# Twelve slots for streamed weights in the place of ten, in one step of a hybrid decoder layer on eight cores

## The chip, the cores and the metric

The kernel runs on one Trainium2 chip, on 8 cores at once; every core takes its own 64 tokens of the prompt and its own decode sequence of 4 tokens, and all eight read the same weights. The metric is the device time in microseconds (us) of the slowest core.

## The reference

One layer of a decoder trunk, in fp32: an RMS norm, one input projection, a state-space branch (S5) and an attention branch side by side, a gated merge with an output projection, then a feed-forward network.

```python
def trunk_layer(x, ...):
    u, q, k, v, logf, gate_ssm, gate_att = project_inputs(x, norm_mix_g, w_in, b_f, q_norm_g, k_norm_g)
    y_ssm, h_re, h_im = s5_branch(u, h0_re, h0_im, ...)
    y_att = attn_fn(q, k, v, logf)
    merged = (jax.nn.sigmoid(gate_ssm) * (y_ssm @ w_br_ssm)
              + jax.nn.sigmoid(gate_att) * (y_att @ w_br_att))
    x = x + merged @ w_out
    xn = rms_norm(x, norm_ffn_g)
    x = x + (jax.nn.silu(xn @ w_ffn_gate) * (xn @ w_ffn_up)) @ w_ffn_down
    return x, k, v, logf, h_re, h_im
```

The model width is 2048, the prompt has 512 tokens, 8 heads of 128, the feed-forward width is 5632. Decode attention reads 16 pages of 128 past keys and 16 of past values per sequence from a paged cache.

## The kernel before

**Units.** Nearly all of the time goes into products of a core's 68 tokens (64 + 4) with weights that are read once. They are cut into 472 units of 128 partitions by 1024 fp32 numbers, 512 KB each. The DMA queue of SyncE (SP) issues one load for each unit, in order (`load`, L454). Each unit then goes through three engines: ScalarE (ACT) rounds it to `w_hi` (`hi_to`, L483), VectorE (DVE) takes the rest, `w_lo` = `w_raw` - `w_hi`, in the place of `w_raw` (`lo_to`, L498), and TensorE (PE) makes six matmuls of 512 columns (`product`: L508 and L509 with `w_hi`, L512 with `w_lo`). The last one raises the semaphore `weights_used` (`s_used`).

**The order of the units.** 0 to 47: the window stage (queries, keys, u; L522). 48 to 135: "the rest", 88 units (`REST_ORDER`): 27 units of gate weights, during which the prompt's scores, softmax and probabilities are made in 4 pairs of heads (`pair_at`), then gate units mixed with "x" units (a piece of the input itself, turned by PE at L1474 and weighed at L1490 to L1495) and "v" units (L1520). In the last 17 of the rest PE also scores the key pages (L1540). 136 to 143: the GLU of the state-space branch. 144 to 159: its branch product, `w_br_ssm`; in units 142 to 156 PE multiplies one page of values behind each unit (`decode_values`, L1621). 160 to 175: `w_br_att`. 176 to 207: `w_out`. 208 to 383: the gate and up weights of the feed-forward network (`U_FFN` = 208, `w_up`). 384 to 471: `w_down`.

**The ring.** `RAW_SLOTS` names which buffers `w_raw` a phase uses, and `RAW_PHASES` the unit at which it begins. The third phase begins at `U_REST` = 48 and has ten: 0 to 3 (always there), 10 to 13 (over the window's rounded input), 8 and 9 (over tables of the state-space branch). It runs to the end. `slots` gives each unit its buffer and the last unit before it in that buffer; `slot_free` (L449 on) makes the load wait until that unit is used, or, for the first unit in a buffer, for what lay there before. So the load of unit n waits for the use of unit n-10. All of it stands in one queue: a load that waits holds back the ones behind it. There are 4 buffers `w_hi` from `U_REST` on.

**What else lies there.** `prob` (2 x 512 numbers a partition, 4 KB) holds the prompt's probabilities; it is last read when PE turns the fourth pair of heads (L1450), whose copies ACT and DVE make (`pt_hi` L1131, `pt_lo` L633 with the semaphore `prompt_prob_lo`, `s_ptl`). `mask_p` and `sel_p` (2 KB each, at `o_bs`) are last read for that pair's scores. In the feed-forward stage `x2_lo` and `h_hi` lie over the place of `prob`.

**Pages.** GpSimd (POOL) gathers pages of the cache by its own DMA queue (L895). Six buffers hold pages of values: the gather of page p waits until PE has used page p-6.

Of the kernel before, what the change touches and what calls it, by code (L numbers as in the profile page):

```python
# [26 lines left out]
HEADS, D_SSM, D_FF = 8, 1024, 5632  # L27
# [51 lines left out]
def u_win(m):  # L79
    return PLACE["win", m]  # L80
# [39 lines left out]
U_REST = len(ORDER)  # L120
# [13 lines left out]
U_FFN = U_OUT + N_OUT * UD  # L134
# [3 lines left out]

RAW_SLOTS = (0, 1, 2, 3, 4, 5, 6, 7), (3, 0, 1, 2), (0, 1, 2, 3, 10, 11, 12, 13, 8, 9)
HI_SLOTS = (0, 1, 2, 3), (0, 1), (0, 1, 4, 5)  # L140
HS_STEP = 27
XO_STEP = 30
RAW_PHASES = u_win(HS_STEP), U_REST
HI_PHASES = u_win(XO_STEP) + 1, U_REST
# [71 lines left out]
def build(nc, a):  # L216
# [10 lines left out]
    class Area:  # L227
# [15 lines left out]
    SLOT = UNIT * 4  # L243
# [23 lines left out]
    o_bs = rest.o  # L267
# [47 lines left out]
    o_u = o_a + HEADS * T * 4  # L315
# [41 lines left out]
    o_ring_x = o_x + KD * T * 4  # L357
    o_past_ring = o_ring_x + KW * T * 4
    in_x = Area(o_x, o_ring_x)
    o_hi_x, in_x.o = in_x.o, in_x.o + 2 * SLOT  # L360
    gates_b = in_x("gates_b", [OWN, D_MODEL])
    prob = in_x("prob", [P, 2, SEQ])
    v_own = in_x("v_own", [P, HEADS, OWN])
# [60 lines left out]
    raw_at = [o_ring + i * SLOT for i in range(ring_r)] + [o_hs + i * SLOT for i in range(4)] \  # L424
        + [o_u, o_u + SLOT] + [o_ring_x + i * SLOT for i in range(4)]
    hi_at = [o_ring + (ring_r + i) * SLOT for i in range(ring_h)] + [o_xo, o_xo + SLOT, o_hi_x, o_hi_x + SLOT]
    w_raw = [at(f"w_raw{i}", [P, UNIT], F32, o) for i, o in enumerate(raw_at)]
    w_lo = [at(f"w_lo{i}", [P, UNIT], F32R, o) for i, o in enumerate(raw_at)]
    w_hi = [at(f"w_hi{i}", [P, UNIT], F32R, o) for i, o in enumerate(hi_at)]
    over_b, in_window = raw_at[8:10], raw_at[10:] + hi_at[4:]  # L430
    raw_slot, raw_before = slots(RAW_SLOTS, RAW_PHASES)
# [14 lines left out]
    def slot_free(eng, n, before, offset):  # L446

        if before is not None:
            eng.wait_ge(s_used, before + 1)  # L449
        elif offset in over_b:  # L450
            eng.wait_ge(s_bu, KH)
        elif offset in in_window:
            eng.wait_ge(s_used, U_REST - 1)
            eng.wait_ge(s_xo, 2)  # L454
# [197 lines left out]
    s_ksq, s_ks, s_kr, s_kn = sem("k_squares_or_x_half_hi"), sem("k_summed"), sem("k_root_ready"), sem("k_normed")  # L652
    s_vtr, s_vout, s_vnew = (sem(n) for n in ("v_new_turned", "v_stored", "v_new_ready"))
    s_px, s_vh, s_vl = sem("inputs_weighted"), sem("value_inputs_hi"), sem("value_inputs_lo")
# [21 lines left out]
    s_npt, s_drec = sem("new_prob_copied"), sem("decode_sum_inverse")  # L676
    s_pv, s_orow, s_otr = sem("decode_values_summed"), sem("decode_rows_copied"), sem("decode_rows_turned")
    s_yc, s_yd, s_gelu, s_y1h, s_y1l = (sem(n) for n in (
# [13 lines left out]
    with nc.Block() as block:  # L692
# [240 lines left out]
        def _(act):  # L933
# [241 lines left out]
            for n in range(N_BR * UH):  # L1175
# [5 lines left out]
                if n == VAL_STEP:  # L1181

                    act.wait_ge(s_pv, 1)
                    act.wait_ge(s_drec, 1)
                    act.activation(o_rows[:, :, :].rearrange("p g d -> p (g d)"), ps[:, 2, 0:2 * P], ACT.Copy,
                                   scale=dec_stat[:, 3:4]).then_inc(s_orow, 1)
                if n == VAL_STEP + 2:
                    act.wait_ge(s_otr, 1)
                    for g in range(2):
                        act.activation(ya_hi[:, 4 * g:4 * g + 4, OWN_P:OWN], decode_out(g), ACT.Copy).then_inc(s_yah, 1)  # L1190
# [64 lines left out]
        def _(pe):  # L1255
# [400 lines left out]
            for n in range(N_BR * UH):  # L1656
# [17 lines left out]
                if n == VAL_STEP + 1:  # L1674
                    pe.wait_ge(s_orow, 1)
                    for g in range(2):
                        mm = pe.transpose(ps[:, 3, g * P:(g + 1) * P], o_rows[:, g, :], ident[:, :])
                    mm.then_inc(s_otr, 1)

# [672 lines left out]
```

## Time and profile before

| | us |
|---|---|
| median of 3 runs | 1088.46 (1084.61, 1088.46, 1137.36) |
| profiled execution, its time | 1084.82 |
| its span on the slowest core (core 7) | 1082.8 |
| spans of the eight cores | 1074.6 to 1082.8 |

The span runs from the first to the last instruction of a core; the 2.0 us between it and the time of that execution lie around it. A row of the profile names the line of the kernel, the engine and the operation, and output<-inputs. "DMA share" is the busy share of the core's 16 DMA engines, "GB/s" what they moved, "PEclk" the granted TensorE clock as a share of full speed (1.00 is 2.4 GHz, half of it 1.2 GHz). "Landing" is the time from the issue of a DMA to the arrival of its data. Units are numbered from 0, also within a stage.

### The profile page before, as it was taken

The page shows a single profiled execution, that of the slowest core. Times are in us where ns is not written, and L with a number is a line of the kernel's source. Part 1 is how long each engine was busy: PE and PEld are TensorE (multiplying, and loading weights), DVE is VectorE, ACT ScalarE, POOL GpSimd, SP SyncE. Part 2 cuts the span into 40 slices and gives each one's busy share as a digit, 9 for nine tenths or more (in the row PEclk, how much of TensorE's full clock was granted, in tenths as well). Part 3 has the DMA queues.
Part 4 walks back from the last instruction along what each step waited for, and adds up shares of the span by engine and source line. Part 5 has one row for each costly group of instructions (what it writes and reads, how often), then busy time and mean ns, then how long its engine had stood idle before and what let it go on. Part 6 is the DMA issues. An engine that isn't in the chain of part 4 may idle for free.

```text
span 1082.7 us, 15624 instructions; the slowest of 8 cores (1074.6 to 1082.8 us)
## 1 busy us (share of the span) xinstructions
PE 1017.3 (94%) x5978; PEld 680.3 (63%) x5978; DVE 794.3 (73%) x1005; ACT 622.9 (58%) x776; POOL 312.3 (29%) x507
## 2 busy tenths in 40 slices
PE   6989999999889999989887998999999999999998
PEld 4769999999635778756644564554444544444444
DVE  5986666785669756645655987888887878878776
ACT  6633333442547544534664777776667767767665
POOL 2592344217699888822240000000000000000000
PEclk9999999999969999989999999999999999999999
DMA  9555223012478666688999999999999999999996
GB/s 277 185 178 184 79 66 111 21 42 87 147 258 260 207 226 217 220 292 257 309 342 312 321 328 341 326 338 331 328 339 324 339 328 330 337 329 335 334 326 242
DMA packets 79769, 274.79 MB, mean 254 GB/s; under 512 B 10172, under 2 KB 10340, under 8 KB 78988
## 3 DMA queue, kind: packets, MB, share of 16 engines
q1 hardware_dynamic: 74384, 255.59, 71.4%
q0 software_dynamic: 5168, 17.94, 5.2%
q8 instruction: 47, 0.77, 0.3%
q14 instruction: 26, 0.21, 0.1%
q10 hardware_dynamic: 144, 0.28, 0.1%
HBM read 272.59 MB, written 1.18 MB: 253 GB/s over the span
## 4 chain that ended last, share of the span: by engine, by line
PE 51%; DMA 26%; DVE 14%; ACT 6%; issue 3%; SPq 0%; ACTq 0%; DVEq 0%
PE ps L522 15%; DMA w_raw<-w_up 13%; DMA w_raw<-w_down 9%; PE ps L512 8%; DVE w_lo L498 7%; PE ps L508 7%; PE ps L509 6%; ACT w_hi L483 4%; DMA page<-cache_v,idx 2%; PE ps L1490 1%; PE ps L1491 1%; PE ps L1495 1%; DMA x_raw<-x_t 1%; PE ps L1308 1%; PE ps L1520 1%
## 5 line engine op out<-in xcount | busy, mean ns | idle before, releaser
L498 DVE TENSOR_TENSOR w_lo<-w_raw,w_hi 128x1024 fp32r<-128x1024 f32 x464 | 571.3, 1246 | 181.1 <-ACT w_hi L483 176.2
L483 ACT ACTIVATE w_hi<-w_raw 128x1024 fp32r<-128x1024 f32 x464 | 487.0, 1058 | 292.3 <-PE ps L522 78.1
L508 PE MATMUL ps<-w_hi,x_hi 128*68 128x512 f32 x352 | 140.1, 398 | 3.0 <-ACT w_hi L483 2.2
L509 PE MATMUL ps<-w_hi,x_lo 128*68 128x512 f32 x352 | 138.5, 393 | 0.0
L512 PE MATMUL ps<-w_lo,x_hi 128*68 128x512 f32 x352 | 115.0, 408 | 5.9 <-DVE w_lo L498 1.9
L522 PE MATMUL ps<-xn_hi,w_hi 128*128 128x258 f32 x512 | 109.4, 296 | 10.1 <-ACT xn_hi L947 10.1
L522 PE MATMUL ps<-xn_lo,w_hi 128*128 128x258 f32 x512 | 105.9, 289 | 0.4 <-DVE xn_lo L1829 0.2
L522 PEld LDWEIGHTS ps<-xn_hi,w_hi 128*128 128x128 f32 x512 | 82.4, 195 | 13.4 <-issue 11.0
L522 PEld LDWEIGHTS ps<-xn_lo,w_hi 128*128 128x128 f32 x512 | 81.5, 194 | 1.2 <-DVE xn_lo L1829 1.2
L512 PEld LDWEIGHTS ps<-w_lo,x_hi 128*68 128x68 f32 x352 | 40.8, 138 | 63.1 <-DVE w_lo L498 50.4
L508 PEld LDWEIGHTS ps<-w_hi,x_hi 128*68 128x68 f32 x352 | 48.5, 138 | 46.5 <-ACT w_hi L483 14.8
L508 PE MATMUL ps<-w_hi,h_hi 128*68 128x512 f32 x176 | 70.0, 398 | 1.3 <-ACT w_hi L483 1.2
L509 PE MATMUL ps<-w_hi,h_lo 128*68 128x512 f32 x176 | 69.1, 393 | 0.0
L522 PE MATMUL ps<-xn_hi,w_lo 128*128 128x258 f32 x512 | 67.4, 284 | 0.0
L509 PEld LDWEIGHTS ps<-w_hi,x_lo 128*68 128x68 f32 x352 | 48.6, 138 | 27.1
L522 PEld LDWEIGHTS ps<-xn_hi,w_lo 128*128 128x128 f32 x512 | 64.2, 190 | 0.8 <-issue 0.8
L512 PE MATMUL ps<-w_lo,h_hi 128*68 128x512 f32 x176 | 58.0, 410 | 3.1 <-DVE w_lo L498 0.2
L508 PE MATMUL ps<-w_hi,value_in 128*68 128x512 f32 x128 | 55.1, 431 | 2.2 <-ACT gates_b L1134 2.2
L509 PE MATMUL ps<-w_hi,value_in 128*68 128x512 f32 x128 | 52.7, 412 | 0.0
L863 POOL TENSOR_TENSOR h_prod<-hs,coef 128x128 f32<-128x128 f32 x66 | 47.0, 713 | 5.1
L865 POOL TENSOR_TENSOR h_t<-h_prod 128x64 f32<-128x64 f32 x68 | 42.2, 621 | 5.3
L512 PE MATMUL ps<-w_lo,value_in 128*68 128x512 f32 x128 | 42.3, 413 | 0.6 <-DVE w_lo L498 0.6
(400 smaller groups left out, 1488.8 us busy)
## 6 DMA issues: line engine op xcount, KB each, us to landing
w_raw<-w_up SPq DMA_DIRECT2D x176, 512.0 KB, 12.4
w_raw<-w_down SPq DMA_DIRECT2D x88, 512.0 KB, 12.5
w_raw<-w_gate SPq DMA_DIRECT2D x64, 512.0 KB, 5.3
w_raw<-w_kvu SPq DMA_DIRECT2D x48, 512.0 KB, 4.6
w_raw<-w_out SPq DMA_DIRECT2D x32, 512.0 KB, 8.2
w_raw<-w_q SPq DMA_DIRECT2D x16, 512.0 KB, 5.9
w_raw<-w_br_ssm SPq DMA_DIRECT2D x16, 512.0 KB, 10.1
w_raw<-w_br_att SPq DMA_DIRECT2D x16, 512.0 KB, 6.6
```

Of the source, the lines that this page charges most:

```text
L483: act.activation(w_hi[hi_slot[n]][:, :], w_raw[s][:, :], ACT.Copy).then_inc(s_hi, 1)
L498: eng.tensor_tensor(w_lo[s][:, :], w_raw[s][:, :], w_hi[hi_slot[n]][:, :].bitcast(F32), ALU.subtract)\
L508: pe.matmul(out, hi(KU * j + kt), whi[:, cols], start=j == 0 and kt == 0, stop=False)
L509: pe.matmul(out, lo(KU * j + kt), whi[:, cols], start=False, stop=False)
L512: mm = pe.matmul(out, hi(KU * j + kt), wlo[:, kt * NT:(kt + 1) * NT], start=False, stop=j == units - 1 and kt == KU - 1)
L522: mm = pe.matmul(ps[:, bank + half, 0:HT], w[:, kt * P:(kt + 1) * P], x[:, s * KW + kt, half * HT:(half + 1) * HT], start=first, stop=last ...
L863: step(pool, pool.tensor_tensor(h_prod[:, :, :, :], x.unsqueeze(1).broadcast_to([P, 2, 2, STILES]), coef[:, :, :, :], ALU.mult))
L865: step(pool, pool.tensor_tensor(h_t[:, :, :], h_prod[:, :, 0, :], h_prod[:, :, 1, :], ALU.add))
L1308: mm = pe.matmul(ps[:, 5, m * 16 * BLOCKS:(m + 1) * 16 * BLOCKS], pw_nat[:, w % 2, s, g, :, :].rearrange("p c n -> p (c n)"), u_nat[:, w / ...
L1490: pe.matmul(ps[:, kt, :], piece(whi, kt, b), pt_hi[:, b, :], start=b == 0, stop=False)
L1491: pe.matmul(ps[:, kt, :], piece(whi, kt, b), pt_lo[:, b, :], start=False, stop=False)
L1495: mm = pe.matmul(ps[:, kt, :], piece(wlo, kt, b), pt_hi[:, b, :], start=False, stop=b == SEQ // P - 1)
```

## The change

Two slots, 14 and 15, are added to the ring from the 30th unit of the rest on (unit 78). Slot 14 lies over `prob`, slot 15 over `mask_p` and `sel_p`. Their first loads (units 78 and 79) wait for `prompt_prob_lo` = 4, that is for `pt_lo` of the fourth pair of heads. From then on the load of unit n waits for unit n-12. From unit 208 on slot 14 is left out again, and the load of unit n waits for unit n-11. Two semaphores of the decode rows are merged into two that exist (`s_orow` into `s_vnew`, `s_otr` into `s_vtr`), with counts of 2 in the place of 1.

```diff
-RAW_SLOTS = (0, 1, 2, 3, 4, 5, 6, 7), (3, 0, 1, 2), (0, 1, 2, 3, 10, 11, 12, 13, 8, 9)
+RING_AT = 30
+RING_12 = (14, 15, 0, 1, 2, 3, 10, 11, 12, 13, 8, 9)
+FFN_AT = (U_FFN - U_REST - RING_AT) % len(RING_12)
+LATE_RING = tuple(n for n in RING_12[FFN_AT:] + RING_12[:FFN_AT] if n != 14)
+RAW_SLOTS = (0, 1, 2, 3, 4, 5, 6, 7), (3, 0, 1, 2), (0, 1, 2, 3, 10, 11, 12, 13, 8, 9), \
+    RING_12, LATE_RING
-RAW_PHASES = u_win(HS_STEP), U_REST
+RAW_PHASES = u_win(HS_STEP), U_REST, U_REST + RING_AT, U_FFN
...
+    o_prob = in_x.o
     prob = in_x("prob", [P, 2, SEQ])
...
-        + [o_u, o_u + SLOT] + [o_ring_x + i * SLOT for i in range(4)]
+        + [o_u, o_u + SLOT] + [o_ring_x + i * SLOT for i in range(4)] \
+        + [o_prob, o_bs]
...
-    over_b, in_window = raw_at[8:10], raw_at[10:] + hi_at[4:]
+    over_prompt = raw_at[14:]
+    over_b, in_window = raw_at[8:10], raw_at[10:14] + hi_at[4:]
...
             eng.wait_ge(s_bu, KH)
+        elif offset in over_prompt:
+            eng.wait_ge(s_ptl, HEADS // 2)
...
-                                   scale=dec_stat[:, 3:4]).then_inc(s_orow, 1)
+                                   scale=dec_stat[:, 3:4]).then_inc(s_vnew, 1)
...
-                    act.wait_ge(s_otr, 1)
+                    act.wait_ge(s_vtr, 2)
...
-                    pe.wait_ge(s_orow, 1)
+                    pe.wait_ge(s_vnew, 2)
...
-                    mm.then_inc(s_otr, 1)
+                    mm.then_inc(s_vtr, 1)
```

No instruction moves on any engine: the rows of the order are the same but for the buffers and what a load waits for. Two places of SP's order show it. The first is at units 76 to 81, two of them before the switch (`w_raw8` is slot 8; "weights_used" is the wait for an earlier unit). Before:

```order
L461 DMA w_raw8_179<-w_gate 128x1024 [waits weights_used]
L461 DMA w_raw9_180<-w_gate 128x1024 [waits weights_used]
L461 DMA w_raw0_171<-w_gate 128x1024 [waits weights_used]
L461 DMA w_raw1_172<-x_t 128x2x512 [waits weights_used]
L461 DMA w_raw2_173<-w_gate 128x1024 [waits weights_used]
L461 DMA w_raw3_174<-w_gate 128x1024 [waits weights_used]
```

And with the change:

```order
L471 DMA w_raw8_179<-w_gate 128x1024 [waits weights_used]
L471 DMA w_raw9_180<-w_gate 128x1024 [waits weights_used]
L471 DMA w_raw14_185<-w_gate 128x1024 [waits prompt_prob_lo]
L471 DMA w_raw15_186<-x_t 128x2x512 [waits prompt_prob_lo]
L471 DMA w_raw0_171<-w_gate 128x1024 [waits weights_used]
L471 DMA w_raw1_172<-w_gate 128x1024 [waits weights_used]
```

The loads of units 78 and 79 have left slots 0 and 1 and wait for the prompt's probabilities; every load behind them has moved two slots back in the ring. The second place is where the feed-forward weights begin (unit 208 is the first `w_up`). Before:

```order
L461 DMA w_raw12_183<-w_out 128x1024 [waits weights_used]
L461 DMA w_raw13_184<-w_out 128x1024 [waits weights_used]
L461 DMA w_raw8_179<-w_out 128x1024 [waits weights_used]
L461 DMA w_raw9_180<-w_out 128x1024 [waits weights_used]
L461 DMA w_raw0_171<-w_up 128x1024 [waits weights_used]
L461 DMA w_raw1_172<-w_up 128x1024 [waits weights_used]
L461 DMA w_raw2_173<-w_up 128x1024 [waits weights_used]
```

And with the change:

```order
L471 DMA w_raw10_181<-w_out 128x1024 [waits weights_used]
L471 DMA w_raw11_182<-w_out 128x1024 [waits weights_used]
L471 DMA w_raw12_183<-w_out 128x1024 [waits weights_used]
L471 DMA w_raw13_184<-w_out 128x1024 [waits weights_used]
L471 DMA w_raw8_179<-w_up 128x1024 [waits weights_used]
L471 DMA w_raw9_180<-w_up 128x1024 [waits weights_used]
L471 DMA w_raw15_186<-w_up 128x1024 [waits weights_used]
```

Behind slot 9 the ring goes on with slot 15: slot 14 has gone, and eleven are left.

## Rows read from the trace of the kernel before

**Rows 1.** The page of core 7: the span in 40 slices, DMA share and GB/s.

```profile
DMA  9555223012478666688999999999999999999996
GB/s 277 185 178 184 79 66 111 21 42 87 147 258 260 207 226 217 220 292 257 309 342 312 321 328 341 326 338 331 328 339 324 339 328 330 337 329 335 334 326 242
```

**Rows 2.** Windows, core 7: stretch, busy us by engine, PEclk, DMA share, GB/s.

```profile
345.00:450.00 105.00, 102.94 (x599) 81.23 (x597) 67.51 (x65) 55.24 (x66) 93.31 (x145) 1.00 0.67 216
510.00:530.00 20.00, 18.44 (x142) 12.71 (x142) 8.87 (x17) 11.47 (x16) 6.65 (x5) 0.81 0.82 257
545.00:575.00 30.00, 23.90 (x234) 12.73 (x233) 14.88 (x14) 12.17 (x13) 7.82 (x7) 1.00 1.00 326
580.00:595.00 15.00, 13.76 (x63) 7.65 (x62) 8.10 (x9) 8.00 (x10) 0.00 (x0) 0.81 0.78 252
595.00:650.00 55.00, 54.57 (x253) 32.34 (x251) 51.05 (x55) 40.65 (x47) 0.00 (x0) 1.00 1.01 325
650.00:1065.00 415.00, 399.09 (x1622) 202.63 (x1622) 332.67 (x298) 289.25 (x294) 0.00 (x0) 1.00 1.00 332
```

**Rows 3.** Waits of ACT from 700 to 1000 us: in total, times, longest.

```profile
ACT w_hi L483 <- DMA w_raw<-w_up: 62.5, 120, 1.8
ACT w_hi L483 <- DMA w_raw<-w_down: 18.7, 35, 1.2
ACT w_hi L483 <- PE ps L512: 10.8, 18, 1.0
```

**Rows 4.** DMA issues on the page of core 7: count, KB each, median us to landing.

```profile
w_raw<-w_up SPq DMA_DIRECT2D x176, 512.0 KB, 12.5
w_raw<-w_down SPq DMA_DIRECT2D x88, 512.0 KB, 12.5
```

**Rows 5.** Chain of waits, core 7, one of the last units: start, us, what.

```profile
1074.53 0.24 PE ps L508
1074.76 0.23 PE ps L509
1074.99 0.24 PE ps L508
1075.22 0.23 PE ps L509
1075.46 0.46 PE ps L512 x2
```

**Rows 6.** Waits of SP's queue from 345 us to the end.

```profile
SPq L461 <- PE ps L512: 484.8, 364, 5.9
```

**Rows 7.** Timeline of DVE, around the end of the prompt's probabilities.

```profile
342.54 0.68 DVE L633 TENSOR_TENSOR pt_lo<-ps,pt_hi 128x512 fp32r<-128x512 f32 x1
```

**Rows 8.** Timeline of SP's queue, units 77 to 82 (the issue alone, merged).

```profile
330.27 5.64 SPq L461 DMA_DIRECT2D w_raw<-w_gate  x2
336.96 0.38 SPq L461 DMA_DIRECT2D w_raw<-x_t  x1
338.36 4.42 SPq L461 DMA_DIRECT2D w_raw<-w_gate  x3
```

**Rows 9.** Timeline of ACT: units 76, 77, 78, then the two halves of 79.

```profile
345.68 2.94 ACT L483 ACTIVATE w_hi<-w_raw 128x1024 fp32r<-128x1024 f32 x3
...
352.55 0.60 ACT L479 ACTIVATE w_hi<-ps 128x512 fp32r<-128x512 f32 x1 [0.72 <-PE ps L1474]
355.69 0.60 ACT L479 ACTIVATE w_hi<-ps 128x512 fp32r<-128x512 f32 x1 [2.54 <-PE ps L1474]
```

**Rows 10.** Loads of weights issued from 345 to 450 us: to landing, min/median/max.

```profile
DMA to landing us min/median/max: 3.4/5.0/7.7
```

**Rows 11.** DMA from 545 to 575 us: queue, packets, MB, share of 16 engines.

```profile
q1 hardware_dynamic: 1259, 4.59, 50.9%
q0 software_dynamic: 1387, 5.14, 48.2%
```

**Rows 12.** Chain of waits, 300 to 620 us: its two longest pieces.

```profile
543.11 14.06 DMA page<-cache_v,idx
...
558.24 19.64 DMA page<-cache_v,idx
```

**Rows 13.** Loads of weights issued from 600 to 625 us: to landing, min/median/max.

```profile
DMA to landing us min/median/max: 7.7/8.2/8.5
```

More of the change, by code:

```diff
@@ L652, in build @@
     s_ksq, s_ks, s_kr, s_kn = sem("k_squares_or_x_half_hi"), sem("k_summed"), sem("k_root_ready"), sem("k_normed")
-    s_vtr, s_vout, s_vnew = (sem(n) for n in ("v_new_turned", "v_stored", "v_new_ready"))
+    s_vtr, s_vout, s_vnew = (sem(n) for n in ("v_new_or_decode_rows_turned", "v_stored", "v_new_or_decode_rows_copied"))
     s_px, s_vh, s_vl = sem("inputs_weighted"), sem("value_inputs_hi"), sem("value_inputs_lo")
@@ L676, in build @@
     s_npt, s_drec = sem("new_prob_copied"), sem("decode_sum_inverse")
-    s_pv, s_orow, s_otr = sem("decode_values_summed"), sem("decode_rows_copied"), sem("decode_rows_turned")
+    s_pv = sem("decode_values_summed")
     s_yc, s_yd, s_gelu, s_y1h, s_y1l = (sem(n) for n in (
```

## The prediction

> **What bounds the kernel now.** I read the slices of the page first [rows 1]: the DMA engines are 90% busy or more from the 20th of the 40 slices to the last, and from the 23rd to the 39th they move 321 to 341 GB/s, whatever stage runs. The windows say it more sharply [rows 2]: from 650 to 1065 us the DMA share is 1.00 at 332 GB/s. Then the waits [rows 3]: from 700 to 1000 us the first engine that takes up a unit, ACT, waits 155 times, 81.2 us together, for a load of weights, and 18 times for PE. So the last 40% of the span runs at the rate at which weights arrive. One unit is 0.524 MB (512 KB, rows 4), so it takes 0.524 MB / 332 GB/s = 1.58 us. PE alone would need 0.24+0.23+0.24+0.23+0.46 = 1.40 us [rows 5]. In a stage bound like that the end comes when the DMA engines have moved the last byte, and only three things move it: the bytes, the rate, and the time in which the engines stood idle earlier.
>
> Where do they stand idle? Rows 2 again: 33% of 345 to 450 us (35 us), 18% of 510 to 530 (3.6 us), 22% of 580 to 595 (3.3 us), nothing after 595. In all of these the cause is the ring: SP's queue waits 364 times for a use by PE [rows 6], since ten units stand loaded or under way and PE is slow there (its clock is 0.81 in two of them).
>
> **The change, part by part.**
>
> 1. *Ten slots to twelve, units 80 to 207.* The load of unit n now starts when unit n-12 is used, in the place of n-10. Where the ring is full and the engines idle, they get two units further ahead of PE. With 35 us of idle time from 345 to 450 us there is room for 2 x 1.58 = 3.2 us of extra loading. From then on the lead of two stays: each later load is asked for at the same event of PE as the load two units before it was. At 595 us, the last moment at which the engines idle, two units more have landed. From there on they are busy without a gap, so the last byte lands 2 x 1.58 = **3.16 us earlier**. This is counted once and not per gap: in each gap the ring is full again two units later, and the gap itself (3.6 and 3.3 us) stays.
>
> 2. *Does the end follow?* At 595 us PE is no further than before, so it has to catch up. It gains 1.58 - 1.40 = 0.18 us a unit as long as weights wait for it, thus 3.16 / 0.18 = 18 units, and the row of waits says that before it had caught up too by 700 us. Even if the turns between tiles double the cost of catching up, it is done well before unit 472. Below: 0 of the gain lost. Above: all of it, if PE or DVE had no reserve; but PE's busy share from 650 to 1065 is 399/415 only by modelled ends, and DVE's is 332.67/415 = 80%, so a unit has 20% of 1.58 us to spare there. I take none lost.
>
> 3. *Eleven slots from unit 208.* The loads under way at a time are landing time over time per unit: 12.5 / 1.58 = 8 [rows 4], of ten slots. Eleven is still more than before; the price is that at the switch one slot of the two is given back while the DMA engines are saturated. What has landed has landed; the engines keep their queue as long as some four are under way (8.2 / 1.58 = 5 at 600 to 625 us [rows 13] already gave a share of 1.01). Cost 0; above, were they to idle for one unit at the start of the feed-forward stage, 1.6 us.
>
> 4. *The wait for the probabilities.* Units 78 and 79 now wait for `pt_lo` of the last pair, which ends at 342.54 + 0.68 = 343.2 us [rows 7]. Before, unit 78 was issued at 330.27 + 5.64 - 0.33 = 335.6 and 79 at 337.0 [rows 8]. So SP's queue stands 7.6 us longer, and 80, 81 and 82, which came from 338.4 on, stand behind it; afterwards their slots are long free and they follow at once. Is unit 78 late? ACT wants it as the third of three at 345.68 + 2 x 0.98 = 347.6 us [rows 9]. Unit 77, the last load before it, was issued at 330.3 [rows 8] and has landed by 343.2, so the engines are free and it lands after 3.4 to 5.0 us [rows 10], at 346.7 to 348.2; at the worst row (7.7) at 350.9, 3.3 us late for ACT. PE's work on it starts only behind the two turns of unit 79, the second of which is over at 355.69 [rows 9]; that is 8 us after ACT began, so a lateness up to some 5 us costs nothing. Unit 79 must have landed for its first turn, just before 352.55; it lands one unit after 78, by 349.8. Cost 0; bounds 0 and 3.3 us.
>
> 5. *The merged semaphores* change two waits from a count of 1 to one of 2 on semaphores whose first count comes some eight units earlier: 0.
>
> 6. *What the deeper ring collides with.* From 545 to 575 us the value pages share the DMA engines with the weights. Both queues get half: 50.9% and 48.2% [rows 11], with a share of 1.00. The chain of waits runs over two page gathers there, 14.06 and 19.64 us [rows 12]. The pages have a window of six, the weights one of ten. If two more weight loads are in the ring but already landed, the same number is under way, and a page takes as long. I take 0; the bound above is two loads ahead of each of the two gathers, 2 x 2 x 1.58 = 6.3 us. The Trainium skill (DMA: Bandwidth & Descriptors, Queues, rings and completion order) has each DMA engine go in turns over the queues that have work, a packet at a time; by it the extra loads wait in their own queue and the sum keeps the 0, by one common line of requests it would take the 6.3. The even halves of rows 11 agree with turns.
>
> Sum: 1084.8 (the profiled execution's own time) - 3.16 = **1081.7 us**. That execution stands at the low end of the runs shown (1084.61 and 1088.46, and one of 1137.36 far off), so the same saving could be read as 1085 in a run like the 1088.46. A measurement of this kernel can tell about 2% from no change, some 22 us; this saving is 0.3%.
>
> **Rivals.**
>
> *The lead is not kept or not cashed (no gain).* Either PE and DVE at the end have less reserve than point 2 says, or the late start of point 4 costs PE its 3.3 us. For it: DVE works 80% of the time and each unit passes three engines one after the other. Against it: ACT's 155 waits for loads [rows 3], which a bound elsewhere would not leave. Time 1084.8.
>
> *Slower: pages behind weights.* The place is 545 to 580 us, units 147 to 157. If the two additional slots become two more loads under way there, and not two more landed units, each page gather of the chain comes 3.16 us later, twice: +6.3, minus the 3.16 kept at the end: 1084.8 + 6.3 - 3.2 = 1088.0. It decides once the loads under way at 545 rise by two. For it: the share is 1.00 there, and when a resource is saturated requests pile up in front of it. Against it: the even halves [rows 11], and the two units that can land in the 35 us of idle time long before.
>
> *A faster rate with more under way.* From 595 to 650 us the rate is 325 GB/s at 5 loads under way, from 650 on 332 at 8 [rows 2, 4, 13]: +2.2% for 3 more. One more slot would then give 0.7% of 415 us = 3.0 us on top: 1081.7 - 3.0 = 1078.7. Against it: 545 to 575 us has more under way, pages and weights together, and only 326. The Trainium skill (Perfetto Trace Analysis, Identifying the Most-Contended Engine) says that for DMA the occupancy misleads and the use of HBM bandwidth counts; with the 358 GB/s a core of its Engine Utilization table, 332 is 93%, and an estimate by it lets the stretch shrink by 415 x (1 - 332/358) = 30 us. Against a large rise: the rate stayed within 325 to 332 over all of rows 2 that are at a share of 1.00.
>
> *The gaps close one by one.* If the ring's gain is paid in each gap and not once (both 510 to 530 and 580 to 595), it is 3.3 + 3.2 = 6.5 us: 1078.3. Against it: the reasoning of point 1.
>
> **How the numbers follow.** Forecast (2 units saved once, 1081.7): 0.62. No gain, 1084.8: 0.14. Slower, 1088.0: 0.10. Faster rate or both gaps, 1078 to 1079: 0.12, of which 0.01 for a rise of the rate so large that the time falls by over 2%. Anything else 0.02. The range has to take in the neighbours at both sides and the spread of undisturbed runs, about 4 us (1084.6 to 1088.5): from 1077, just under the two faster cases, to 1089, just over the slower one. Over 2% faster needs more than 22 us: 0.02 with some of the unnamed; over 2% slower 0.01; within 2% 0.97.
>
> **What would show it.** In the profile after: unit loads from about 345 us on issued at the same events of PE but two units ahead; the DMA share unchanged at 0.78 to 0.82 in the two gaps and 1.00 after; landing times near 12.5 + 1.6 = 14 us in the feed-forward stage, since one more load stands in the queue; the end of the DMA stream about 3 us earlier. Point 4 is wrong if ACT waits for `w_gate` or PE's L1474 for a load at about 347 to 356 us by more than 1 us; point 6 is wrong if PE's waits for pages grow by some 6 us; point 2 is wrong if ACT's waits for loads are gone near the end. The forecast as a whole is wrong if the rate in 650 to 1065 us leaves 329 to 335 GB/s, since 1% there is 4 us, more than the saving.

## The result and the profile after

With the two slots the kernel takes 1082.97 us in the median of 8 runs; the kernel before, run in turn with it on the same chip, 1087.88 us in the median of 8. Four of these 16 runs, three of before and one of after, took over 15 us longer than any other of their kernel (in the one of after a die ran at a granted clock of 0.81); the medians here include such runs, and the ratios leave them out. The ratio is 0.9969, with an interval of [0.9955, 0.9983]: 3.4 us less, from 1.8 to 4.9, and not the 4.9 us by which the two medians differ. The prediction was 1081.7 us by a saving of 3.16 us. The profiled execution of after took 1082.78 us (span 1080.6 us on core 3, the slowest), against 1084.8 us for the one of before. So two profiled executions differ by 2.0 us, less than the kernels do in the median, and single numbers have to be read with that in mind.

The page of after (core 3), the span in 40 slices (DMA share and GB/s), answers to [rows 1], which is core 7:

```profile
DMA  8555223012486976798999999999999999999997
GB/s 270 186 180 190 79 62 116 21 40 89 144 261 190 304 242 214 229 299 272 325 329 265 312 328 338 326 340 326 333 337 328 341 329 330 332 331 335 324 339 237
```

The picture is the old one: 90% and more from the 20th slice on, and before it the same hollow. What differs is in the 13th and 14th slice (324 to 378 us): 190 and 304 GB/s, where before had 260 and 207. There the loads first stand behind the new wait and then come in a burst (the wait itself is shown on core 7 below). The windows of core 7, which [rows 2] show for before:

```profile
345.00:450.00 105.00, 102.04 (x580) 79.11 (x579) 68.70 (x67) 55.69 (x68) 93.52 (x147) 1.00 0.72 232
510.00:530.00 20.00, 16.99 (x162) 11.72 (x162) 12.70 (x21) 11.04 (x15) 6.07 (x6) 1.00 0.95 317
580.00:595.00 15.00, 13.68 (x73) 7.62 (x74) 6.40 (x9) 6.18 (x9) 0.00 (x0) 0.77 0.74 251
650.00:1065.00 415.00, 400.26 (x1641) 206.22 (x1640) 335.95 (x303) 292.60 (x298) 0.00 (x0) 1.00 1.00 332
```

The first row has 232 GB/s in the place of 216. That is 1.7 MB more in 105 us, over three units of 0.52 MB, because a part of it is loads that stood behind the new wait before 345 us (f_switch_at_42 below, twelve slots without that wait, has 226 in the mean of the cores, and kernels with ten slots 215). The lead itself is counted further down. The last row has the same share of 1.00 and the same 332 GB/s. So the last 40% of the span still run at the rate of the DMA engines, and that rate has not changed. The gap from 580 to 595 us is still there (0.74 on this core; 0.91 over the eight cores, against 0.94 before), as the prediction said. The one from 510 to 530 reads 0.95 and not 0.82, but this window is no evidence: its PEclk is 1.00 here and 0.81 there, and over the eight cores the share is 0.90 on average, against 0.87 before.

ACT's waits from 700 to 1000 us, the page's row on the loads, and the landing times of the loads issued from 700 to 1000 us, all on core 3, the slowest of after (on core 7, the slowest of before, the median landing time in this stretch was 12.6 us):

```profile
ACT w_hi L493 <- DMA w_raw<-w_up: 61.9, 121, 1.0
ACT w_hi L493 <- DMA w_raw<-w_down: 17.9, 34, 1.4
...
w_raw<-w_up SPq DMA_DIRECT2D x176, 512.0 KB, 13.9
```

```profile
DMA to landing us min/median/max: 11.5/14.1/15.2
```

ACT waits 155 times for 79.8 us, before 155 times for 81.2 [rows 3]: what bounds the stage has not moved. A load takes 1.5 us longer, about the 1.58 us of one more load ahead of it in the queue.

Then the new wait. SP's queue on core 7 around units 76 to 79, and DVE's two rows at the end of the probabilities, which answer to [rows 7, 8]:

```profile
334.59 14.66 SPq L471 DMA_DIRECT2D w_raw<-w_gate  x3
349.29 0.43 SPq L471 DMA_DIRECT2D w_raw<-x_t  x1
```

```profile
348.21 0.68 DVE L643 TENSOR_TENSOR pt_lo<-ps,pt_hi 128x512 fp32r<-128x512 f32 x1
349.43 0.69 DVE L504 TENSOR_TENSOR w_lo<-ps,w_hi 128x512 fp32r<-128x512 f32 x1 [0.54 <-ACT w_hi L489]
```

The three merged issues are units 76, 77 and 78: the third one is over at 334.59 + 14.66 = 349.25 us, 0.4 us behind `pt_lo` (348.89). The prompt's attention ends 5.7 us later than in [rows 7] (343.2). The order of the engines is the same, and this date moves as much without the change: in the one execution of before, the last `pt_lo` ends between 343.2 and 351.9 us on the eight cores, and core 7 is the earliest of them. In the execution of after it ends between 343.2 and 352.0. ACT's timeline there, which answers to [rows 9]:

```profile
351.36 2.00 ACT L493 ACTIVATE w_hi<-w_raw 128x1024 fp32r<-128x1024 f32 x2
353.83 1.06 ACT L493 ACTIVATE w_hi<-w_raw 128x1024 fp32r<-128x1024 f32 x1 [0.46 <-DMA w_raw<-w_gate]
```

Unit 78 lands 0.46 us after ACT could have taken it, at 353.8 us. The waits from 350 to 375 us on core 7 say what comes of it:

```profile
DVE w_lo L504 <- ACT w_hi L489: 4.9, 4, 2.5
ACT w_hi L489 <- PE ps L1484: 4.9, 3, 2.5
...
ACT w_hi L493 <- DMA w_raw<-w_gate: 0.5, 1, 0.5
PEld ps L1484 <- DMA w_raw<-x_t: 0.4, 1, 0.4
```

The last two rows are the waits for loads (units 78 and 79), 0.5 and 0.4 us. On the other cores of after none is longer than 0.7 us, and four of the eight cores have none. PE waits for DVE and ACT just as in the same stretch before, moved by 6 us, whose two first rows are:

```profile
DVE w_lo L494 <- ACT w_hi L479: 4.8, 4, 2.5
ACT w_hi L479 <- PE ps L1474: 4.7, 3, 2.5
```

Last, the pages. In the stretch from 545 to 575 us the queues on core 3 share as in [rows 11], and the chain of waits of core 7 runs over the same two gathers as in [rows 12]:

```profile
q0 software_dynamic: 1417, 5.27, 53.9%
q1 hardware_dynamic: 1286, 4.68, 46.0%
```

```profile
544.37 14.42 DMA page<-cache_v,idx
559.86 20.09 DMA page<-cache_v,idx
```

14.42 and 20.09 us, before 14.06 and 19.64: 0.8 us more for both, where a queue that puts weights ahead of pages would have shown 6. PE's waits for pages from 535 to 595 us add up to 7.5, 7.9, 6.2 and 8.5 us on cores 1, 3, 5 and 7; before to 7.6, 8.5, 7.8 and 9.1. Over all eight cores the mean is 6.5 us, before 7.6.

### The profile page after: what moved, and what is told of

Read it like the earlier page. It is cut to its first block, busy times and chain, and to the rows that moved or that the text cites. A ratio compares the mean times of both kernels' runs of the same rounds, so it can differ in the third digit from the quotient of the medians.

```text
span 1080.6 us, 15624 instructions; the slowest of 8 cores (1068.8 to 1080.6 us)
## 1 busy us (share of the span) xinstructions
PE 1015.0 (94%) x5978; PEld 680.0 (63%) x5978; DVE 796.2 (74%) x1005; ACT 622.7 (58%) x776; POOL 313.7 (29%) x507
## 4 chain that ended last, share of the span: by engine, by line
PE 49%; DMA 26%; DVE 17%; ACT 5%; issue 3%; SPq 0%; ACTq 0%; DVEq 0%
PE ps L532 15%; DMA w_raw<-w_up 13%; DVE w_lo L508 10%; DMA w_raw<-w_down 9%; PE ps L522 7%; PE ps L518 6%; PE ps L519 6%; ACT w_hi L493 3%; DMA page<-cache_v,idx 2%; PE ps L1500 1%; PE ps L1501 1%; PE ps L1505 1%; PE ps L1318 1%; PE ps L1530 1%; PE ps L1523 1%
## 5 line engine op out<-in xcount | busy, mean ns | idle before, releaser
L532 PEld LDWEIGHTS ps<-xn_lo,w_hi 128*128 128x128 f32 x512 | 81.2, 194 | 1.3 <-DVE xn_lo L1839 1.3
```

The source lines that it names most:

```text
L532: mm = pe.matmul(ps[:, bank + half, 0:HT], w[:, kt * P:(kt + 1) * P], x[:, s * KW + kt, half * HT:(half + 1) * HT], start=first, stop=last ...
```

## The experiments

**What the trace of after left open.** It agrees with a lead of two units that is carried to the end, but so it does with rivals: the saving could be the wider ring of the feed-forward stage itself (eleven in the place of ten), or the gaps between. The kernels below come in three groups, each on one chip with the kernel before beside it. The absolute times differ between the chips (before: 1094.28, 1096.24 and 1093.20 us in the median), so only the ratios are compared. Each kernel was run 6 to 13 times, before 19 to 34 times on each chip. All kernels below but j_semaphores_alone are built from the kernel after, so they have the merged semaphores too. To write rings easily, a helper works out the order of the slots at a switch; kernel k_change_again is the change itself, as it was, on the third chip:

```diff
+def ring_at(unit, slots, ring, start, new=()):
+    turn = (unit - start) % len(ring)
+    return tuple(new) + tuple(n for n in ring[turn:] + ring[:turn] if n in slots)
...
+TEN = (0, 1, 2, 3, 10, 11, 12, 13, 8, 9)
```

### Group 1: when are the two slots needed?

**a_ten_from_208.** The change, but both slots are given back at unit 208:

```diff
+RING_A = ring_at(U_REST + 30, set(TEN) - set(()), TEN, U_REST, (14, 15))
+RING_B = ring_at(U_FFN, set(RING_A) - set((14, 15)), RING_A, U_REST + 30, ())
...
+RAW_PHASES = u_win(HS_STEP), U_REST, U_REST + 30, U_FFN
```

> The changed kernel with both new slots given back at unit 208, so that the feed-forward stage has ten slots as before. If the gain is a lead of two units that is won before the DMA engines are saturated for good (595 us) and then carried (theory 1), nothing is lost by giving the slots back in the saturated stretch: ratio to before 0.997 (-3.2 us), the same as the change. If the gain comes from a higher rate with more loads under way (theory 2), it goes with the slot: ratio 1.000, with 8 loads under way in place of 9 in the stage.

Measured: 1090.77 us, ratio 0.9966 [0.9948, 0.9984]. The whole saving is there without a wider ring in the feed-forward stage.

**b_ten_from_160.** The same, but the slots are given back at unit 160, ahead of the last gap:

```diff
-RING_B = ring_at(U_FFN, set(RING_A) - set((14, 15)), RING_A, U_REST + 30, ())
+RING_B = ring_at(U_BRA, set(RING_A) - set((14, 15)), RING_A, U_REST + 30, ())
...
-RAW_PHASES = u_win(HS_STEP), U_REST, U_REST + 30, U_FFN
+RAW_PHASES = u_win(HS_STEP), U_REST, U_REST + 30, U_BRA
```

> Twelve slots from unit 78 to 159, ten again from unit 160, so before the idle stretch of 580 to 595 us. Theory 1: on the cores that idle there for 3 us or more (the slowest ones of before) the lead is used up in that gap, which closes from 3.3 us to almost nothing, or rather opens by the two units that may no longer be loaded: ratio 1.000 (0 us), at most 0.999 if cores without a gap set the end. If the lead could be kept by having been ahead earlier, whatever the ring is at 595 us: ratio 0.997. Theory 2 gives 1.000 too.

Measured: 1093.63 us, ratio 1.0001 [0.9985, 1.0018]. The saving is gone. Where it went is in the window from 575 to 595 us, first of a_ten_from_208 (core 3), then of b_ten_from_160 (core 5):

```profile
575.00:595.00 20.00, 15.85 (x102) 9.02 (x103) 10.75 (x12) 8.60 (x12) 0.00 (x0) 0.91 0.93 272
```

```profile
575.00:595.00 20.00, 13.97 (x87) 7.57 (x87) 8.27 (x10) 6.94 (x9) 0.00 (x0) 0.83 0.74 216
```

The share of one core says little here, since this gap hangs on where PE and its clock stand in that execution. All eight cores say more. The DMA share from 575 to 595 us, cores 0 to 7, read from the windows of each core, and the mean:

```
ten slots (before)        0.98 0.98 0.94 0.98 0.92 1.00 1.01 0.84   0.956
ten slots (j_semaphores)  0.84 0.93 1.00 0.97 0.93 0.96 1.01 0.95   0.949
twelve (after)            0.97 0.94 1.00 0.87 1.01 1.01 0.85 0.81   0.932
twelve (k_change_again)   0.93 1.00 0.96 1.00 0.99 1.00 0.96 0.90   0.968
twelve, ten from 208 (a)  0.97 0.96 1.01 0.93 0.97 0.97 1.01 0.98   0.975
twelve, ten from 160 (b)  0.91 0.92 0.86 0.81 0.85 0.74 0.88 0.77   0.843
fourteen from 154 (d2)    1.01 1.01 1.01 1.01 1.01 1.00 1.01 1.01   1.009
```

With the slots given back ahead of it the gap is wider: 0.843 against 0.932 to 0.975 is 2 to 3 us of idle time in 20. That is where theory 1 has the lead handed back: with two slots fewer, the ring is full two units earlier in the gap. With ten and with twelve slots the gap is the same within what one execution of each can tell (0.949 and 0.956; 0.932 to 0.975).

**c_eleven_from_208.** Ten slots as before, and only from unit 208 on the eleventh:

```diff
+RING_A = ring_at(U_FFN, set(TEN) - set(()), TEN, U_REST, (15,))
...
+RAW_PHASES = u_win(HS_STEP), U_REST, U_FFN
```

> The kernel before with one slot more (slot 15) from unit 208 on only, in the stretch that is saturated. Theory 1: no idle time is left there to fill, so the time stays: ratio 1.000 (0 us), only the landing times grow from 12.5 to 14 us. Theory 2 (a faster rate with more under way): 0.7% of 415 us, -3 us: ratio 0.997, and the rate from 650 to 1065 us rises from 332 to 334 GB/s.

Measured: 1094.01 us, ratio 0.9995 [0.9972, 1.0018]. The interval just leaves out the 0.997 of the theory of a faster rate. That theory also wanted 0.7% more rate, and there is none: from 700 to 1000 us the mean of the eight cores is 328 GB/s here as in a_ten_from_208 and b_ten_from_160, which have ten slots there. Its loads land after

```profile
DMA to landing us min/median/max: 12.2/14.3/15.8
```

so the additional slot is in use, as one more load in the queue, and no gain shows. The theory of a faster rate falls, at this depth.

**e_eight.** The other direction, eight slots from unit 48 on:

```diff
-TEN = (0, 1, 2, 3, 10, 11, 12, 13, 8, 9)
+TEN = (0, 1, 2, 3, 10, 11, 12, 13)
```

> The kernel before with two slots fewer (without 8 and 9) from unit 48 to the end. Theory 1: two units less of lead, +3.2 us, ratio 1.003; the stretch from 650 us on stays saturated at 332 GB/s as 6 loads are under way in place of 8. If the rate depends on the loads under way as theory 2 has it (2.2% for three), it is +1.5% of 415 us = 6 us more: ratio 1.009. If PE is reached late in the stage before (a landing time of 3.4 to 7.7 us there is no problem), nothing is added.

Measured: 1101.21 us, ratio 1.0073 [1.0057, 1.0089], thus 8 us more. Two units fewer are 3.2 us. The rate in the feed-forward stage is that of the others:

```profile
700.00:1000.00 300.00, 288.69 (x1171) 144.97 (x1168) 237.10 (x209) 205.49 (x208) 0.00 (x0) 1.00 1.00 327
```

Over the eight cores it is 328. So some 5 us came from somewhere else: the theory of the rate had the 1.009, but through a fall of the rate that is not there. The profiled execution (1097.15 us) is the fastest of its six, and up to 650 us it has moved 133.4 MB a core, against 134.4 to 135.0 in four profiles with ten slots up to there: about the two units (1.05 MB). Two kernels of the other groups ask where the rest could be.

### Group 2: another point to switch, six slots, and more than twelve

**f_switch_at_42.** The change, with the switch 12 units later (unit 90), so that no load stands behind the probabilities:

```diff
+RING_A = ring_at(U_REST + 42, set(TEN) - set(()), TEN, U_REST, (14, 15))
+RING_B = ring_at(U_FFN, set(RING_A) - set((14,)), RING_A, U_REST + 42, ())
...
+RAW_PHASES = u_win(HS_STEP), U_REST, U_REST + 42, U_FFN
```

> The change with the switch to twelve slots at unit 90 (42nd of the rest) in the place of 78, so that SP's queue does not stand for the prompt's probabilities: they are long done when it comes to the load of unit 90. If the wait costs nothing on the path (my step 4: unit 78 lands 0.5 us late for ACT, and PE has 8 us of margin there), the time is that of the change: ratio 0.997 (-3.2 us), since idle time enough is left from 390 to 510 us. If the late loads of units 78 to 82 cost PE up to 3.3 us: ratio 0.994.

Measured: 1091.54 us, ratio 0.9959 [0.9942, 0.9977]. It holds the 0.997 of a free wait, and the 0.994 of a wait that costs 3.3 us lies just outside. By itself this leaves room for a cost of the wait of up to some 3 us (0.9970 - 0.9942); its middle is 1.2 us under the change's 0.9970.

**g_six_from_208.** Ten slots, and from unit 208 on six:

```diff
+RING_A = ring_at(U_FFN, set(TEN) - set((10, 11, 12, 13)), TEN, U_REST, ())
...
+RAW_PHASES = u_win(HS_STEP), U_REST, U_FFN
```

> The kernel before with ten slots up to unit 207 and six from unit 208 on (without 10 to 13). It measures what loads under way are worth in the saturated stretch: some three of six slots stand between landing and use, so 4 loads are under way in place of 8. Theory 1 (only idle time counts): the engines stay at a share of 1.00 and 332 GB/s as long as they always have a load to move; PE, which stood 2 to 4 units behind, gives no trouble: ratio 1.000 to 1.003. If the rate follows the loads under way (2.2% for three): -3%, ratio 1.012 or more. The eight-slot run lost 8 us where the lead alone is worth 3.2; if a narrow window costs rate or leaves gaps, it shows here the more.

Measured: 1108.90 us, ratio 1.0132 [1.0103, 1.0162]: 14.5 us more. The windows of its core 3:

```profile
650.00:700.00 50.00, 44.42 (x182) 22.38 (x180) 38.75 (x42) 36.66 (x43) 0.00 (x0) 1.00 0.97 299
700.00:1000.00 300.00, 280.53 (x1125) 138.61 (x1126) 228.47 (x202) 198.23 (x202) 0.00 (x0) 1.00 0.99 315
```

Here the rate does fall, to 315 GB/s on this core, the slowest, from 328. The cores lose unequal amounts: from 700 to 1000 us they run at 315 to 327, at 321 in the mean, and from 650 to 1065 us at 319 in the mean. 415 us x (328/319 - 1) is 11.7 us; averaged over the cores and the runs that the ratio takes in, the spans are 10.5 us longer than those of before, and the slowest core, which is the metric, loses 14.5. The DMA share hides most of this. Core 2 reads 1.00 at 318 GB/s:

```profile
700.00:1000.00 300.00, 283.58 (x1137) 139.65 (x1138) 231.95 (x205) 200.68 (x203) 0.00 (x0) 1.00 1.00 318
```

The Trainium skill says of DMA (Perfetto Trace Analysis, Identifying the Most-Contended Engine) that the occupancy misleads and the use of HBM bandwidth counts; this row agrees. The 358 GB/s a core of its Engine Utilization table was the ground for a rival, and from 700 to 1000 us no core of any kernel here went over 334.

**d_fourteen_from_168.** The change, and from unit 168 to 207 two slots more, which lie over the scores of the decode rows:

```diff
+RING_B = ring_at(U_BRA + 8, set(RING_A) - set(()), RING_A, U_REST + 30, (16, 17))
+RING_C = ring_at(U_FFN, set(RING_B) - set((14, 16, 17)), RING_B, U_BRA + 8, ())
...
+        + [o_prob, o_bs] + [o_past_ring, o_past_ring + SLOT]
...
+        elif offset in over_scores:
+            eng.wait_ge(s_dtr, DEC_GROUPS)
```

> The change with two slots more (over the decode scores, which are dead by then) from unit 168 to 207, so that fourteen stand open in the idle stretch of 575 to 595 us; eleven from 208 as in the change. Two landing semaphores of the window stage are used again for them. Theory 1: on a core that still idles 3 us there, up to two units more are loaded, -3.2 us beyond the change; on cores without a gap nothing. The slowest cores are those with a gap (cores 3 and 7: 3.2 and 4.2 us of idle time), so the slowest core gains about 2 to 3 us: ratio 0.994 to 0.995. If the gain were one of slots as such and idle time had no part in it, the change's 0.997.

Measured: 1091.20 us, ratio 0.9955 [0.9933, 0.9976]. The last gap is closed: the mean share of the eight cores from 575 to 595 us is 1.005.

**h_thirteen_then_fourteen.** The same, as early as the memory comes free: thirteen slots from unit 78 (the third over the stage of the keys), twelve from 148, fourteen from 154:

```diff
+RING_A = ring_at(U_REST + 30, set(TEN) - set(()), TEN, U_REST, (14, 15, 18))
+RING_B = ring_at(U_BRS + 4, set(RING_A) - set((18,)), RING_A, U_REST + 30, ())
+RING_C = ring_at(U_BRS + 10, set(RING_B) - set(()), RING_B, U_BRS + 4, (16, 17))
+RING_D = ring_at(U_FFN, set(RING_C) - set((14, 16, 17)), RING_C, U_BRS + 10, ())
...
+        elif offset in over_stage:
+            eng.wait_ge(s_ks, HEADS)
```

> Thirteen slots from unit 78 (the third new one over the window's stage buffer, given back at unit 148), twelve from 148, fourteen from 154 (two over the decode scores) to 207, eleven from 208. Theory 1: the lead at 595 us is that of the ring at the last idle moment, fourteen slots, four units over before, as far as the idle time from 575 to 595 allows: -3.2 us for what the change has and up to -3.2 more where a gap is left: ratio 0.994. The two slots opened at unit 154 let two loads more start at some 538 us, in the saturated stretch, where nothing but the pages can pay for them: if pages stand behind weights (the rival), PE's waits for pages grow by up to 6 us and the ratio is 0.997 to 1.000.

Measured: 1088.60 us, ratio 0.9945 [0.9930, 0.9961], 6.0 us less than before and the lowest ratio of all kernels here. Core 0, from 575 to 595 us:

```profile
575.00:595.00 20.00, 16.62 (x112) 9.40 (x111) 12.68 (x14) 10.12 (x13) 0.00 (x0) 1.00 1.02 320
```

### Group 3: the rest, and the change once more

**i_eight_from_208.** Ten slots up to unit 207 and eight from there, to see whether the extra 5 us of e_eight come from the saturated stretch:

```diff
+RING_A = ring_at(U_FFN, set(TEN) - set((12, 13)), TEN, U_REST, ())
```

> Ten slots up to unit 207, eight from unit 208 on. Eight slots from unit 48 on cost 8 us, of which the missing lead of two units explains 3.2. If the other 5 us are a price of the narrow ring in the saturated stretch, this kernel shows them: ratio 1.004 to 1.005. If the saturated stretch needs only 6 loads under way (its rate was 327 GB/s with eight slots as with ten), the ratio is 1.000 and the 5 us were lost ahead of unit 208.

Measured: 1094.72 us, ratio 1.0013 [0.9998, 1.0028], thus 0 to 3 us. The expected 1.004 of a narrow ring that costs 5 us is outside. From 650 to 1065 us the rate is 328 GB/s on average over the cores, as with ten slots. So at least a part of the extra loss of e_eight is not a loss of the stretch from unit 208 on; where it is, this kernel does not show.

**j_semaphores_alone.** The kernel before with the two merged semaphores and nothing else:

```diff
-                    act.wait_ge(s_otr, 1)
+                    act.wait_ge(s_vtr, 2)
...
-                    pe.wait_ge(s_orow, 1)
+                    pe.wait_ge(s_vnew, 2)
```

> The kernel before with the two semaphores of the decode rows merged, and nothing else of the change. No wait is longer by it: ratio 1.000. Anything away from that would have to be taken off the ratio of the ring.

Measured: 1094.04 us, ratio 1.0003 [0.9984, 1.0021]. No cost shows, and one above 2.3 us is outside the interval.

**k_change_again.** The change itself.

> The change as it is, on the chip of this group, beside the runs with fourteen slots. Theory 1: 0.997 as measured before (-3.2 us), whatever the chip's rate is, since two units take 1.58 to 1.60 us each.

Measured: 1090.63 us, ratio 0.9970 [0.9952, 0.9989]. The 0.9969 of the first runs is found again beside other runs of before.

**d2_fourteen_from_154.** As d_fourteen_from_168, with the two slots 14 units earlier, to see whether what h has over d is the earlier opening or the thirteenth slot:

```diff
-RING_B = ring_at(U_BRA + 8, set(RING_A) - set(()), RING_A, U_REST + 30, (16, 17))
+RING_B = ring_at(U_BRS + 10, set(RING_A) - set(()), RING_A, U_REST + 30, (16, 17))
```

> The change with the two slots over the decode scores opened at unit 154 in the place of 168, so in the middle of the stretch that weights and value pages share (their first loads start at some 538 us). Theory 1: the engines are at a share of 1.00 there, so the two loads gain nothing before the pages end, and the idle stretch of 575 to 595 us is filled as with the switch at 168: ratio 0.995. If pages stand behind weights as in the rival of the prediction: the stretch of the pages, 43 to 44 us long from unit 142 to 156, grows by 3 to 6 us and the ratio is 0.997 to 1.000.

Measured: 1088.87 us, ratio 0.9963 [0.9947, 0.9978]. The intervals of d, d2 and h lie over each other, and d2's holds the change's own 0.997 too. So the three don't tell the opening from the thirteenth slot. Their middle, 0.9954, is 1.6 us below the change, where two more units would be 3.2; of the three only h is by itself clear of 0.9969. The twelve-slot kernels on the same chips are the closer comparison. Averaged over the eight cores and the runs that the ratios take in, the spans of d are 1.5 us and those of h 2.4 us shorter than those of f_switch_at_42, and those of d2 1.5 us shorter than those of k_change_again (the 95% interval of h goes from 0.9 to 3.9, those of d and d2 reach 0). On the slowest core h is 1.4, d2 1.5 and d 0.2 us shorter. So fourteen slots are likely better than twelve by 1 to 2 us. In the mean of the cores the full 3.2 us were hardly there to be had: the gap that twelve slots leave from 575 to 595 us is 0.5 to 1.4 us of idle time in the mean of the cores (an estimate, 20 us x (1 - 0.975) to 20 us x (1 - 0.932)).

### The megabytes moved

The lead can be counted. This is what the DMA view gives as moved, in MB, as a mean over the eight cores of one profiled execution: up to 328 us, from 328 to 450 us (the hollow in which the lead is won), up to 595 us, and from 328 to 595 us. One unit is 0.52 MB:

```
                        to 328   328 to 450    to 595   328 to 595
ten slots   before       46.24        27.16    116.97        70.73
            j            45.87        27.20    116.58        70.71
            c            45.74        27.36    116.76        71.02
            i            45.82        26.95    116.73        70.91
            g            45.53        27.02    116.13        70.60
twelve      after        46.02        28.05    117.66        71.64
            f            45.90        28.44    117.75        71.85
            a            45.69        28.23    116.91        71.22
            k            45.81        28.08    116.66        70.85
to unit 159 b            45.64        28.37    116.94        71.31
fourteen    d            45.75        28.12    117.56        71.81
  later     d2           45.91        28.07    118.32        72.41
thirteen    h            45.91        28.77    118.34        72.43
eight       e            44.83        27.07    115.58        70.75
```

From 328 to 450 us the five kernels with ten slots move 27.14 MB in the mean and the seven that have twelve by then (d and d2 too, as their slots 16 and 17 come later) 28.19: 1.05 MB more, which is two units, with no overlap between the two groups. The one with thirteen, h, has 1.63 MB more, and three units are 1.57. Up to 500 us the difference of two units still stands: 42.07 against 41.00 MB. So the lead is won in the hollow, and its size is the number of new slots.

From 328 to 595 us the picture is less sharp. The means are 70.79 MB with ten slots, 71.39 with twelve and 72.22 with the three that end at fourteen: +0.60 and +1.43 MB, against 1.05 and 2.10 for two and four units, within a spread from 70.85 to 71.85 among executions with twelve slots. At 595 us the count also holds how far PE has come in that one execution. For that reason it cannot tell b_ten_from_160 (71.31) from twelve slots. The spans of the same executions go along with it: averaged over the cores, the profiled execution of b took 1.6 us less than b's runs in the mean, and that of a_ten_from_208 2.8 us more than a's. That b loses the lead rests on its twelve runs and on the share from 575 to 595 us, not on this count. With eight slots the megabyte is missing already at 328 us, since there that ring is in force from unit 48 on; from there to 595 us it moves as much as ten.

## Why the prediction was right

1. *Two units, counted once, 3.16 us.* It held: 3.4 us [1.8, 4.9] in the first runs, 0.9970 in k_change_again, and 1.05 MB more between 328 and 450 us. That it is won in the hollow is shown by that count; that it is carried to the end, by a_ten_from_208 (kept with ten slots from 208) and b_ten_from_160 (lost when they go ahead of the last gap). The gap stays with twelve slots, as the prediction said. The rival in which each gap pays by itself (6.5 us, a ratio of 0.994) lies outside the intervals of the change and of all twelve-slot kernels (their lower ends are 0.9942 to 0.9955). The absolute 1082.97 us is 1.3 us over the forecast, whose base of 1084.8 was at the low end of the runs, as the prediction says.
2. *The end follows.* ACT's 155 waits for loads are still 155, at 332 GB/s, and the ratio shows that nothing of size was lost. The forecast's 18 units for catching up weren't tested by themselves.
3. *Eleven slots and the one given back, cost 0.* a_ten_from_208 gives back two at the same place and keeps 0.9966, and the DMA share of after is 1.00 from 595 to 700 us over the eight cores. The bound of 1.6 us isn't reached. The landing time of 14 us came as said (14.1). One argument of this step was too generous: that the engines keep their queue as long as some four loads are under way. In g_six_from_208 a load lands after 6.3 us (core 0), which is 6.3 / 1.6 = 4 under way, an estimate, and there the rate fell and 14.5 us were lost. With eleven slots the step did not need it.
4. *The wait for the probabilities, cost 0, bounds 0 and 3.3.* The cost held; the date it was worked out from was the most favourable of eight. On core 7 of before the last `pt_lo` ends at 343.2 us, on the others at up to 351.9, and on core 7 of after at 348.9, where unit 78 was issued 13 us after unit 77. It still cost little, since ACT's own work there comes later by the same 5.7 us (351.36 against 345.68), and ACT waited 0.46 us. The prediction's sign of being wrong was a wait over 1 us. In the execution of after the longest on any core is 0.7; in later ones single cores pass the sign (PE 1.3 us on core 4 of k_change_again and on core 5 of a_ten_from_208, ACT 1.1 on core 7 of the latter), with 0.9970 and 0.9966 all the same. So the wait is not free on every core; what it costs at the end is small and not resolved, and f_switch_at_42 by itself only excludes the 3.3 us.
5. *Merged semaphores, 0.* j_semaphores_alone has 1.0003 [0.9984, 1.0021].
6. *Pages, 0, bound 6.3.* The two gathers of the chain took 0.8 us more, PE's waits for pages not more than before. The rival of 1088.0 us is refuted for twelve slots, and the queues' shares stay near one half each (53.9% and 46.0%). But with twelve the condition of the rival, more loads under way at 545 us, is met only in part: on core 3 the loads issued from 540 to 570 us land after 14.4 us in the median, in before after 12.3. It is met in d2_fourteen_from_154, where they land after 19.6 us. The pages are not slower for it. On the same core they land after 15.3 us in the median, in before after 14.7, and the longest gather of the chain takes 19.56 us, in before 19.78. So the loads wait for each other and the pages do not wait for them:

```profile
DMA to landing us min/median/max: 16.2/19.6/23.7
...
558.59 19.56 DMA page<-cache_v,idx
```

The rival of a faster rate was refuted from above: c_eleven_from_208 doesn't gain, and the kernels with eight, ten and eleven slots in the feed-forward stage all have 328 GB/s there in the mean of the eight cores, on the three chips of the experiments. Its observation, more in flight and a faster rate, does hold lower down: with six slots the mean is 321. The ring of ten already stood on the flat part, and so would one of eight.

What stays open: the extra loss of e_eight, 8.0 us where the lead explains 3.2 and i_eight_from_208 0 to 3 more. Averaged over the cores, e_eight is 4.6 us over before (3.0 to 6.0) and i_eight_from_208 0.7, so more than half of the extra is in how far the slowest core stands from the others, as in g_six_from_208 (14.5 us on the slowest core, 10.5 in the mean). Why a narrow ring hits that core is not shown. No kernel here has eight slots only up to unit 207.

## What to carry to other kernels

If a kernel ends in a stretch in which the DMA engines are never idle, look for the last moment at which they were idle. Here each of the first two new slots was worth one transfer (1.58 us), being open at that moment, once, however many gaps lay ahead of it, and nothing when it came later (c_eleven_from_208) or went sooner (b_ten_from_160). Two more brought 1 to 2 us, as the last gap held less idle time than two transfers by then. So memory that is free only in the middle of a kernel can be lent to the ring up to the saturated stretch and taken back there. And a ring has to be deep enough for the rate as such, which the share of busy time doesn't show (1.00 at 318 GB/s on core 2 of g_six_from_208): read GB/s, and on all cores, since one core can stand 2% off the mean.

## What was not expected of the hardware

- With all eight cores loading, the rate differs between groups of runs. From 700 to 1000 us before and after had 333 GB/s in the first runs, all kernels with eight slots or more 328 in the mean of the cores on three chips of the experiments. 415 us x (333/328 - 1) = 6.3 us, against 5.3 to 8.4 us between the 1087.88 us there and the 1093.2 to 1096.2 on the others. Before itself was profiled only in the first runs, and the change, run in both places, has 333 and 328; whether the chip or the time of the runs makes it is not shown.
- With six loads of 512 KB admitted at a time the DMA engines are shown as 99% busy and move 321 GB/s in the mean of the cores, 315 on the slowest; with eight, ten or eleven 328. The loss of 2% from ten to six slots in the mean, 4% on the slowest core, cost 14.5 us.
- The cores of one execution run the same program and are far apart already at a third of the span: in before the last `pt_lo` ends between 343.2 and 351.9 us, a spread of 8.7 us, and the ends of the cores are 8.2 us apart (1074.6 to 1082.8). A margin read from one core (8 us in the prediction) should be held against that.
